# Recurrent chunks: the triangular factor T turned in 32x32 blocks by VectorE, first keys turned whole, own terms in their own banks, the identity added on GpSimd, and a new order of the steps

## What was changed

- Before, TensorE made T at each level by products of its own (and the first T by a product with the identity); VectorE masked it. After, TensorE makes only U at levels 0 to 3. VectorE turns the tile of U (for the first, L) in blocks of 32 x 32 into a buffer TR, drains, and writes the masked result into T, only in the columns that the level changes (half of them; the mask constant is kept at that width). Six T tiles exist, with the identity written once. T of the last level still comes from TensorE.
- ScalarE copies U at levels 0 to 3 only after VectorE has turned it.
- The first keys are turned by four whole 128x128 transposes in place of 32 products of 64 x 64.
- The own terms go to banks 2 and 3, which T used, and wait for the x products instead of G and QT; G and QT have banks 6 and 7 to themselves and wait for the chain before.
- GpSimd adds the identity to L in place of VectorE.
- The order of the steps is another, and decays, keys and ends are placed by direction.

```diff
@@ -77,7 +77,9 @@
             r, c = t[:, None] >> j, s[None, :] >> j
             same = (r >> 1) == (c >> 1)
             lev.append(same & ((r & 1) == 1) & ((c & 1) == 0) if d == 0 else same & ((r & 1) == 0) & ((c & 1) == 1))
-    put("level", np.concatenate([m | (t[:, None] == s[None, :]) for m in lev], 1))
+    def written(i):
+        return (s >> (i // 2)) & 1 == i % 2
+    put("level", np.concatenate([(m | (t[:, None] == s[None, :]))[:, written(i)] for i, m in enumerate(lev)], 1))
     put("reset", np.tile(np.arange(TOK // CH * (CH + 1)) % (CH + 1) != 0, (P, 1)))
 
...
-            Tt = [arena2(f"Tt{i}{l}", [P, 8, CH], off=(16 + 2 * i) * K1) for i in range(2)]
+            tail_end = 56 * K1 + 4 * 4 * (TOK // CH) * (CH + 1)
+            T34 = arena2(f"T34{l}", [P, 2, 8, CH], off=16 * K1)
+            T12 = place(f"T12{l}", [P, 2, 8, CH], at=at_wlo0)
+            T0 = arena(f"T0{l}", [P, 8, CH], off=54 * K1)
+            T5 = arena(f"T5{l}", [P, 8, CH], off=tail_end)
+            TR = arena(f"TR{l}", [P, 8, CH], off=tail_end + 2 * K1)
+            Tt = [T0[:], T12[:, 0], T12[:, 1], T34[:, 0], T34[:, 1], T5[:]]
             UT = arena2(f"UT{l}", [P, 8, CH], off=20 * K1)
             G = arena2(f"G{l}", [P, 8, CH], off=42 * K1)
...
@@ -1742,6 +1750,15 @@
             seen_both = const[:, a0:a0 + 4 * CH].rearrange("p (d n) -> p d n", d=2).unsqueeze(2) \
                 .to_broadcast([P, 2, 2, 2 * CH])
             levels = cc("level").rearrange("p (j d b) -> p j d b", j=6, d=2)
+
+            def written(ap, lv, way=4 * CH):
+
+                w = 1 << lv
+                return bass.AP(ap.tensor, ap.offset, [ap.ap[0], [way + w, 2], [CH, 4], [2 * w, CH // (2 * w)], [1, w]])
+
+            def level_mask(lv):
+                w = 1 << lv
+                return levels[:, lv].rearrange("p d (k w) -> p d k w", w=w).unsqueeze(2).to_broadcast([P, 2, 4, CH // (2 * w), w])
             ends_at = ltmp[:].rearrange("p a b -> p (a b)")
 
...
-            def T_at(d, r_):
-                return bank(2 + d)[:, CH * r_:CH * r_ + CH]
-
             def U_at(d, r_):
                 return bank(4 + d)[:, CH * r_:CH * r_ + CH]
 
-            def pe_turned_L(e, j):
-
-                wait(e, unit, 1, j, 1)
-                for d, r_, pi, dh, rp, tp in both_ways():
-                    ins = e.matmul(T_at(d, r_)[rp, :], MB[j % 2][rp, dh, 0, :], ident2[rp, :], start=True, stop=True)
-                ins.then_inc(T_made.sem, 1)
+            def T5_at(d, r_):
+                return bank(4 + d)[:, 4 * CH + CH * r_:4 * CH + CH * r_ + CH]
 
             def pe_level(e, j, lv):
 
-                def operands(dh, rp, tp):
-                    if lv == 0:
-                        return Tt[0][rp, dh, :], MB[j % 2][rp, dh, 0, :], rp
-                    src, out = (rp, tp) if lv % 2 else (tp, rp)
-                    return Tt[lv % 2][src, dh, :], UT[src, dh, :], out
-                wait(e, T_out, 6, j, lv + 1)
                 if lv:
+                    wait(e, T_out, 5, j, lv)
                     wait(e, U_out, 5, j, lv)
-                if lv < 5:
+                else:
+                    wait(e, T0_out, 1, j, 1)
+                    if j:
+                        wait(e, inverse, 1, j - 1, 1)
+                for at in (T5_at, U_at) if lv == 4 else (U_at,):
                     for d, r_, pi, dh, rp, tp in both_ways():
-                        t_, ut, out = operands(dh, rp, tp)
-                        ins = e.matmul(T_at(d, r_)[out, :], ut, t_, start=True, stop=True)
-                    ins.then_inc(T_made.sem, 1)
-                for d, r_, pi, dh, rp, tp in both_ways():
-                    t_, ut, out = operands(dh, rp, tp)
-                    ins = e.matmul(U_at(d, r_)[out, :], t_, ut, start=True, stop=True)
+                        src, out = (tp, rp) if lv % 2 else (rp, tp)
+                        t_, ut = Tt[lv][src, dh, :], UT[src, dh, :] if lv else MB[j % 2][src, dh, 0, :]
+                        l_, r = (ut, t_) if at is T5_at else (t_, ut)
+                        ins = e.matmul(at(d, r_)[out, :], l_, r, start=True, stop=True)
                 ins.then_inc(U_made.sem, 1)
 
...
-                    for d, hp, e_, pi, dh, re, rp, tp in quarters():
-                        a = (2 * d + hp) * CH
-                        e.matmul(bank(e_)[tp, a:a + CH], AR_of(j)[re, d, hp, 0, rp], ident2[re, :], start=True, stop=True)
+                    for d in range(2):
+                        for hp in range(2):
+                            e.transpose(bank(0)[:, (2 * d + hp) * P:(2 * d + hp + 1) * P], AR_of(j)[:, d, hp, 0, :], ident)
                 else:
                     wait(e, ab_out, 2, j, 2)
                     for d, r_, pi, dh, rp, tp in both_ways():
-                        e.matmul(bank(d)[tp, r_ * CH:r_ * CH + CH], MK[j % 2][rp, dh, 0, :],
+                        e.matmul(bank(0)[rp, dh * CH:(dh + 1) * CH], MK[j % 2][rp, dh, 0, :],
                                  vtok[rp, T[d], r_ * CH:r_ * CH + CH], start=True, stop=True)
                 for d in range(2):
                     for hp in range(2):
-                        ins = e.transpose(bank(d)[:, 256 + hp * P:256 + (hp + 1) * P], BK[:, d, hp, 2 + i, :], ident)
+                        ins = e.transpose(bank(1)[:, (2 * d + hp) * P:(2 * d + hp + 1) * P], BK[:, d, hp, 2 + i, :], ident)
                 ins.then_inc((turned_ab, turned_kw)[i].sem, 1)
 
             def pe_xa(e, j):
                 wait(e, kw_out, 2, j, 2)
                 wait(e, inverse, 1, j, 1)
                 if j:
-                    wait(e, y_added, 1, j - 1, 1)
+                    wait(e, G_out, 1, j - 1, 1)
...
+                    if has_y(j - 1):
+                        wait(e, QT_out, 1, j - 1 - first_y, 1)
                 for d, r_, pi, dh, rp, tp in both_ways():
                     a = r_ * 2 * CH
-                    ins = e.matmul(bank(6 + d)[rp, a:a + 2 * CH], UT[tp, dh, :], AW[j % 2][tp, dh, :, :],
+                    ins = e.matmul(bank(6 + d)[rp, a:a + 2 * CH], UT[rp, dh, :], AW[j % 2][rp, dh, :, :],
                                    start=True, stop=True)
                 ins.then_inc(xa.sem, 1)
 
@@ -1870,13 +1879,15 @@
                                    start=True, stop=True)
                 ins.then_inc(gq.sem, 1)
 
-            def chain_bank(j, pi):
-
-                return bank((2 if j == LAST else 6) + pi)
-
-            def own_at(d, hp, pi, re, what, j):
+            def read_before(e, j):
+
+                if j:
+                    wait(e, state, 2, j - 1, 2)
+                    wait(e, y_added, 1, j - 1, 1)
+
+            def own_at(d, hp, pi, re, what):
                 a = 4 * CH * what + (2 * d + hp) * CH
-                return chain_bank(j, pi)[re, a:a + CH]
+                return bank(2 + pi)[re, a:a + CH]
 
             def steps_of(step):
...
-                    wait(e, G_out, 1, j, 1)
-                    if has_y(j):
-                        wait(e, QT_out, 1, j - first_y, 1)
+                    wait(e, xa_out, 2, j, 2)
+                    read_before(e, j)
                 for hp, what, four in steps_of(step):
                     if what and not has_y(j):
...
                 T = [order[d][LAST] for d in range(2)]
                 MBj, MKj, AWj = MB[LAST % 2], MK[LAST % 2], AW[LAST % 2]
+                if part == 0:
+                    read_before(e, LAST)
                 for step in range(2):
...
-                        ins = e.matmul(own_at(d, hp, pi, re, what, j), l_, r_, start=False, stop=False,
+                        ins = e.matmul(own_at(d, hp, pi, re, what), l_, r_, start=False, stop=False,
                                        skip_group_check=True)
                 ins.then_inc(chain.sem, 1)
 
-            def act_decays(a, j):
+            def act_decays(a, j, d):
                 if j >= 2:
...
+                else:
+                    wait(a, T_out, 5, j, 5)
                 a.activation(UT[:].rearrange("p (d r) b -> p d r b", d=2), both_banks(2), ACT.Copy).then_inc(U_out.sem, 1)
 
             def act_turned(a, j, i):
                 out = (ab_out, kw_out)[i]
                 wait(a, (turned_ab, turned_kw)[i], 1, j, 1)
-                if i == 0:
-                    quarter = by_head(PW[0][:, :], 4 * CH).rearrange("p e (g b) -> p e g b", b=CH)
...
-                a.activation(dst, quarter, ACT.Copy).then_inc(out.sem, 1)
-                blocks = PW[0][:, :].rearrange("p (d n) -> p d n", d=2)[:, :, 256:512].rearrange("p d (g b) -> p d g b", b=CH)
-                dst = (MB[j % 2][:, :, 2, :], MK[j % 2][:, :, 0, :])[i].rearrange("p (d g) b -> p d g b", d=2)
-                a.activation(dst, blocks, ACT.Copy).then_inc(out.sem, 1)
+                for b, dst in ((0, AW[j % 2][:, :, i, :]), (1, (MB[j % 2][:, :, 2, :], MK[j % 2][:, :, 0, :])[i])):
+                    a.activation(dst, bank(b).rearrange("p (g b) -> p g b", b=CH), ACT.Copy).then_inc(out.sem, 1)
 
             def xa_block(d):
```

(172 more changed lines are left out.)

18 lines of the change are left out of this document (6 added, 12 removed).

## What the kernel has to compute

```python
def rwkv_scan(state0, terms, reverse, with_output):
    ...
    def step(S, inp):
        w_t, k_t, v_t, a_t, b_t = inp[-5:]
        sa = jnp.einsum('bhvk,bhk->bhv', S, a_t)
        S = S * w_t[:, :, None, :] + sa[..., None] * b_t[:, :, None, :] + v_t[..., None] * k_t[:, :, None, :]
        y_t = jnp.einsum('bhvk,bhk->bhv', S, inp[0]) if with_output else None
        return S, y_t
    S, ys = lax.scan(step, state0, xs, reverse=reverse)
...
def rwkv_mixer(lat, ctx, w0, w_up, a0, a_up, k_k, k_a, r_k, ln_g, ln_b, need_ctx_out):
    ...
    for d, reverse in ((0, False), (1, True)):
        ...
        s_ctx, y_c = rwkv_scan(state0, tc, reverse, need_ctx_out)
        _, y_l = rwkv_scan(s_ctx, tl, reverse, True)
    ...
```

## The kernel as it stood

| quantity | value |
|---|---|
| time, median of 3 runs | 2526.31 us (2522.22 to 2527.21) |
| the profiled execution's own time | 2527.36 us |
| its span in the trace | 2525.6 us |
| TensorE busy | 2353.5 us (93%) |
| VectorE busy | 1288.5 us (51%) |
| ScalarE busy | 961.5 us (38%) |
| GpSimd busy | 164.4 us (7%) |
| mean granted clock of TensorE | 0.981 |

### Profiler output for the unedited kernel

How to read it: one execution, slowest core, us unless ns; L and a number is a source line. 1 busy time by engine, 2 the same in 40 slices (tenths; PEclk the granted TensorE clock), 3 DMA queues, 4 the chain that set the end, 5 groups by cost and what they waited for, 6 DMA issues and landing times.

```text
span 2525.6 us, 46169 instructions
## 1 busy us (share of the span) xinstructions
PE 2353.5 (93%) x19240; PEld 1855.5 (73%) x19240; DVE 1288.5 (51%) x1949; ACT 961.5 (38%) x1603; POOL 164.4 (7%) x217
## 2 busy tenths in 40 slices
PE   6999999878989999887989989999999989999999
PEld 4777777777857766776766656888887667888887
DVE  4347643545364753544476664555424665555422
ACT  3225443334343444343355554322223554322222
POOL 0000000344000000144000000000000010000000
PEclk9999999899999999999999999999999999999999
DMA  7721112000112111100232212333333222333332
GB/s 268 258 84 34 34 39 59 19 4 12 59 34 75 42 43 55 43 4 12 59 92 59 59 42 67 92 92 99 96 93 111 61 65 75 90 93 99 96 92 80
DMA packets 300541, 182.49 MB, mean 72 GB/s; under 512 B 5290, under 2 KB 284476, under 8 KB 300236
## 3 DMA queue, kind: packets, MB, share of 16 engines
q1 hardware_dynamic: 286940, 150.50, 20.3%
q10 hardware_dynamic: 12480, 25.17, 2.8%
q0 software_dynamic: 944, 4.27, 0.5%
HBM read 177.80 MB, written 2.12 MB: 71 GB/s over the span
## 4 chain that ended last, share of the span: by engine, by line
PE 80%; DVE 9%; ACT 5%; DVEq 3%; issue 3%; ACTq 1%; DMA 0%; SPq 0%
PE PW L323 12%; PE PW L325 11%; PE PW L324 11%; PE PW L413 6%; PE PW L414 6%; PE PW L415 6%; PE PW L1224 2%; PE PW L1267 2%; PE PW L1806 1%; PE PW L1810 1%; DVE wlo L245 1%; PE PW L2980 1%; PE PW L980 1%; PE PW L598 1%; PE PW L1831 1%
## 5 line engine op out<-in xcount | busy, mean ns | idle before, releaser
L245 DVE TENSOR_TENSOR wlo<-wraw,whi 128x1024 fp32r<-128x1024 f32 (+1 forms) x272 | 329.4, 1211 | 378.6 <-ACT whi L238 355.9
L238 ACT ACTIVATE whi<-wraw 128x1024 fp32r<-128x1024 f32 (+1 forms) x272 | 283.6, 1043 | 267.7 <-PE PW L325 256.4
L413 PE MATMUL PW<-hhi,whi 128*128 128x512 f32 (+1 forms) x880 | 323.5, 368 | 11.8 <-DVEq L3189 7.0
L323 PE MATMUL PW<-hhi,whi 128*128 128x512 f32 (+1 forms) x824 | 315.5, 383 | 0.0
L324 PE MATMUL PW<-hhi,wlo 128*128 128x512 f32 (+1 forms) x824 | 315.0, 382 | 0.0
L325 PE MATMUL PW<-hlo,whi 128*128 128x512 f32 (+1 forms) x824 | 314.9, 382 | 0.0
L414 PE MATMUL PW<-hhi,wlo 128*128 128x512 f32 (+1 forms) x880 | 305.9, 348 | 0.0
L415 PE MATMUL PW<-hlo,whi 128*128 128x512 f32 (+1 forms) x880 | 305.7, 347 | 0.0
L413 PEld LDWEIGHTS PW<-hhi,whi 128*128 128x128 f32 x880 | 167.6, 190 | 57.1 <-issue 24.0
L414 PEld LDWEIGHTS PW<-hhi,wlo 128*128 128x128 f32 x880 | 167.9, 191 | 21.8 <-issue 3.3
L415 PEld LDWEIGHTS PW<-hlo,whi 128*128 128x128 f32 x880 | 167.4, 190 | 21.7
(11 more groups left out here) (478 smaller groups left out, 4210.2 us busy)
## 6 DMA issues: line engine op xcount, KB each, us to landing
wraw<-in_w_in SPq DMA_DIRECT2D x68, 512.0 KB, 3.9
mod_w<-in_mod_w ACTq DMA_DIRECT2D x12, 2048.0 KB, 10.9
wraw<-in_ffn_w_gate SPq DMA_DIRECT2D x44, 512.0 KB, 3.8
wraw<-in_ffn_w_up SPq DMA_DIRECT2D x44, 512.0 KB, 3.8
wraw<-in_ffn_w_down SPq DMA_DIRECT2D x32, 512.0 KB, 3.7
wraw<-in_attn_w_in SPq DMA_DIRECT2D x24, 512.0 KB, 3.7
wraw<-in_w_out SPq DMA_DIRECT2D x16, 512.0 KB, 3.7
wraw<-in_rg_w_in SPq DMA_DIRECT2D x16, 512.0 KB, 3.9
```

What stands on the lines that cost most here:

```text
L238: act.activation(whi[:, slot, 0:kb, :], wraw[:, slot, 0:kb, :], ACT.Copy).then_inc(S("w_hi"), 1)
L245: dve.tensor_tensor(wlo[:, slot, 0:kb, :], wraw[:, slot, 0:kb, :], whi[:, slot, 0:kb, :].bitcast(F32), ALU.subtract).then_inc(S("w_split"), 1)
L323: pe.matmul(acc, wh[:, k, :], rhi[:, k0 + k, s0:s1], start=a, stop=False)
L413: e.matmul(acc, whi[:, u % 2, k, :], rhi[:, k0 + k, s0:s1], start=k == 0, stop=False)
```

## Measured

Faster: a run takes 1.6% less time than it did.

The kernel after takes 2486.31 us (median of 4 runs, 2483.05 to 2488.66) against 2526.46 us before (4 runs): ratio 0.9844, 95% interval 0.9827 to 0.9861, or 40.2 us faster. The range of the prediction, 2470 to 2514 us, holds it; the predicted 2490 us is 3.7 us off.

A forecast was written before the change was run, and what follows sets the result against it. TensorE was taken to bound each slot of the scans: 23.4 - 3.6 = 19.8 us with its idle time unchanged, 36 us over ten slots, so 2526.3 - 36 = 2490 us, range 2470 to 2514 us.

The forecast's parts named there:

- The first step: Steady slot of about 23.4 us in the two scans: set by TensorE, busy 18.4 to 18.5 us, plus almost 5 us waiting.
- the other 5 us of the slot: Almost 5 us a slot in which TensorE waits for a neighbour or its own instructions; taken as unchanged.
- the product term: TensorE's work in each slot: products of T, turn of L and small key turns removed, whole transposes added; 3.6 us less.
- the two waiting terms: TensorE's waits in a slot, for neighbours and for its own instructions: almost 5 us together, forecast unchanged.
- The predicted 36 us: Saving over ten full slots of the scans, each going from 23.4 to 19.8 us.
- the level path of some 13 us: Six levels of a batch, about 2.1 us each with handovers; claimed to fit in a slot beside the other batch's work.
- The way to a slower kernel that the prediction named: In-order TensorE waits 0.8 us more for VectorE at 60 levels: 48 us against 36 saved, 2538 us; chance of slower 0.08.
- VectorE's bill: VectorE per slot: loses 4.8 us, gains 5.9 us (five transposes at 0.69, six half-tile masks at 0.41), about 12.1 us.
- GpSimd's addition: GpSimd gains one addition of a double-size tile per slot, 1.5 us, staying under 20 us.
- the own terms in their own banks: Own terms moved to their own banks in the scans: can shorten waits a little more; no size given.

## Looking back

### Why the prediction came true, and where its sum was off

The main cause: the scans ran at the pace of TensorE (a slot, from level 0 of one batch to level 0 of the next, took 23.3 us in the steady part of the first scan before and 18.4 us after), and the change took 160 small products of 64 x 64 (with their weight loads 320 instructions) from each of twelve batches, and 28 more where four whole turns replace 32 small ones; in return VectorE got five turns of 0.72 us a batch. Putting the same number of idle products back, with everything else of the change kept, took the kernel to 2525.8 us (beside the path of the levels) and 2529.8 us (in it), 1.0014 and 1.0017 times the 2523.3 us of the kernel before on the same chip, where the change alone is at 0.9844: without the removal of these products nothing of the gain in the whole time is left. In the ten slots alone 36 of the 44 us came back (180.9 us with the change, 216.6 and 216.8 with the products put back, 225.1 before). The other 8 us belong to the rest of the change, and in these two runs they were lost again outside the slots.

The first step, that TensorE and not VectorE, ScalarE or GpSimd sets a slot, was right. But the prediction counted one of TensorE's two costs. It took 3.6 us of product time from each slot and held the other 5 us of the slot fixed. The figures of four slots below are of the steady ones of the first scan, at a granted clock of 1.00 before and after.

- Product time fell by 2.9 us a slot, not 3.6 (73.7 to 62.2 us in four slots). The change also turned the layout of U: the product of U with the turned keys now uses two quadrants of the array where it used four, and so does the product of the key scores with the values. The groups of these lines in the four slots, first before, then after (busy us, mean ns), show 2.9 and 1.5 us more, 1.1 us a slot together, that no term of the sum had. That the use of two quadrants is the reason was not tried by itself:

```profile
L1861 PE MATMUL PW<-AW,UT 64*64 64x128 f32 x132 | 4.8, 274 | 0.0
L1847 PE MATMUL PW<-rvt,MK 64*64 64x64 f32 x128 | 2.9, 221 | 0.0
```

```profile
L1870 PE MATMUL PW<-AW,UT 64*64 64x128 f32 x128 | 7.7, 269 | 0.0
L1854 PE MATMUL PW<-rvt,MK 64*64 64x64 f32 x128 | 4.4, 218 | 0.0
```

- TensorE's waiting that no other engine explains fell by 1.65 us a slot (9.5 to 2.9 us in four slots). The four steady slots of the second scan show the same, 9.5 to 2.9 us. The prediction had it as unchanged; this is the term that was missed. Before, TensorE took 6215 matmuls and weight loads in 93.1 us, 66.8 a microsecond; with the small products put back, 67.0 and 67.1; after the change 63.8; with TensorE's time put back as 28 long products a batch in place of 160 small ones, 61.3. The kernels near 67 waited 8 to 10 us in four slots, the other two 2.9 and 0.6 us. (One trace leaves some 2 us open here: with the identity added by VectorE again and TensorE's work as in the kernel after, it was 5.0 us.) The kernel with the long products took 2510.6 us although TensorE was busy as long as with the small ones, 21.7 us over the kernel after against 43: about half of the gain is the time of the products and about half the number of instructions. The transfers show what the waiting is for. Queue 8 of the same stretches, before and after:

```profile
q8 instruction: 24, 0.39, 1.8%
```

```profile
q8 instruction: 18, 0.29, 1.5%
```

  that is 63 and 62 bytes per matmul or weight load: instructions are brought while the kernel runs, about 260 to a packet, and fewer were needed. TensorE also stops in the midst of 32 products of one step that wait for nothing new, here in the kernel before after four of them:

```profile
531.35 0.28 PE L1806 MATMUL PW<-Tt,UT 64*64 64x64 f32 x3
533.31 0.62 PE L1806 MATMUL PW<-Tt,UT 64*64 64x64 f32 x26 [1.69 <-issue]
```

  and it goes on 2.8 us after a packet of queue 8 began (530.52 us). So it is each time: all eight unnamed waits over 0.3 us in the four slots before, all four after and all twelve with the small products put back beside the levels end 2.2 to 3.0 us after the start of such a packet, and the packets come some 3.3 to 5 us apart. TensorE stood for instructions that were still on their way. What sets the pace of that supply was not tried.

- Together a steady slot lost 2.9 + 1.65 + 0.3 (less waiting on others) = 4.8 us where 3.6 were forecast: the product term came out 0.7 us short, and the two waiting terms, forecast as zero, gave 1.95. Over all ten slots it was 4.4 us each. The two slots of the second scan that make no outputs gained only 2.5 and 3.1 us (19.8 and 20.8 to 17.3 and 17.6), where TensorE is busy for just 13.7 us. Its waits in these two slots of the kernel after:

```profile
PE PW L1817 <- DVE T L2079: 4.3, 4, 1.3
PE PW L1817 <- ACT UT L2002: 1.5, 2, 1.0
PE PW L1838 <- DVE MB L2062: 1.1, 2, 0.6
```

  Of these 6.9 us, 5.8 are the path of the levels. The first slot of each scan gained more than any other, 5.3 and 5.4 us (21.7 to 16.4 and 16.3), and there the granted clock rose too. The first slot of the first scan, before and after:

```profile
479.04:500.77 21.73, 17.51 (x553) 16.20 (x553) 7.92 (x12) 7.08 (x16) 7.67 (x14) 0.77 0.01 3
```

```profile
480.25:496.64 16.39, 10.18 (x333) 8.90 (x332) 9.77 (x16) 7.07 (x17) 11.90 (x17) 0.92 0.02 3
```

  The prediction read the clock in steady slots only; how much of these 10.7 us is the clock and how much the 220 fewer products was not separated. Outside the ten slots 2.7 us were given back, and 44.2 less 2.7 is the 41.5 us of the spans. The predicted 36 us was near the 40.2 us measured in part because these errors offset each other.

One more step held only in part: that the level path of some 13 us "still fits in a slot beside the other batch's work". TensorE takes its steps in one order, and in four slots it stood 6.0 us for VectorE's masks and 1.2 us for ScalarE's copies of U, where before it had stood 3.3 us for those copies; its waits for the score masks and for QT, 6.1 us before, are gone. With each tile of U turned a second time, 38 us of path in all by estimate and no more work for TensorE, the kernel took 2516.2 us, 29.8 us over the kernel after. A steady slot took up about half of such a lengthening: four of them grew by 4.6 us where VectorE was busy 10.6 us longer, four others by 5.6 for 9.9. The first slots of the two scans grew by 10.1 us for eight turns, at granted clocks of 0.75 and 0.57 against 0.92, so part of the 29.8 us is not the path. The way to a slower kernel that the prediction named was real in its mechanism, and smaller. It forecast 0.8 us more waiting at each of 60 levels; the trace shows 0.75 us for the masks at each of eight levels in four slots, two of six per batch, where other steps in between did not cover it.

VectorE's bill was set too low in the masks. The turns took 0.72 us (0.69 estimated), near the 0.69 us of an addition of an equal tile. The Trainium skill, Vector Engine (DVE) Microarchitecture Reference, section 3.8 on the reshape front-end, has the 32 x 32 transpose sustain one element per cycle and lane; the trace agrees in that 512 elements cost a turn 0.72 us and an addition 0.69 us. The half-tile masks took 0.55 us on average where 0.41 was taken, and VectorE was busy 12.9 us a slot, not 12.1. GpSimd's addition took 1.09 us, not 1.5, and giving it back to VectorE changed nothing that can be seen (ratio 0.9845, interval 0.9815 to 0.9875, against 0.9844).

The prediction also remarked that the own terms in their own banks can shorten waits a little. In the four steady slots of the first scan TensorE's waits for the score masks and for QT, 6.1 us before, are gone after the change and stay gone with the products put back. Which of the new banks, the new order and the four whole turns the 8 us of the slots come from is not shown, nor whether the longer path through VectorE would do without the new order: no kernel had it in the old one.

### What to carry to other kernels

Where an in-order engine is the limit, count its instructions as well as its time: here many small products cost about as much again in supply as in work, and the sign of it in the profile was waiting that no engine explains and that ends 2.2 to 3.0 us after an instruction packet began. And an operation moved to an idle engine is paid in path length: slack is shown by what the limiting engine waits for at the handover, not by the idle share of the engine that takes the work over.

### What was not expected of the hardware

Some operations of VectorE grew long beside GpSimd. The timeline of the kernel after, around 573 us:

```profile
573.07 3.44 POOL L2285 TENSOR_TENSOR v<-v,z 128x1536 f32<-128x1536 f32 x1 [0.15 <-issue]
573.19 3.61 DVE L2116 TENSOR_TENSOR SH<-ST,ltmp 128x256 f32<-128x256 f32 x1
```

The decay of the state by VectorE, 0.42 us in the median, took 3.61 us and ended 0.3 us after GpSimd's product of two tiles. The half-tile masks of T are of the same kind: both inputs lie in SBUF, where the old masks read PSUM and took 0.69 us. They take 0.43 us in the median and up to 1.74 us. A long and a short one:

```profile
558.62 0.73 POOL L2038 TENSOR_TENSOR AR<-AR,r 128x256 f32<-128x256 f32 x1
558.82 0.81 DVE L2079 TENSOR_TENSOR T<-TR,const 128x256 f32<-128x256 f32 x1
559.62 2.56 POOL L2051 TENSOR_SCALAR BK<-BK,ltmp 128x128 f32<-128x128 f32 x4 [0.27 <-issue]
561.28 0.43 DVE L2079 TENSOR_TENSOR T<-TR,const 128x256 f32<-128x256 f32 x1
```

In the whole first scan the masks and decays that begin under a GpSimd operation with two tiles take up to 0.99 us, and the one of 3.61 us; those that lie beside its operations with one tile and a scalar take 0.42 to 0.49 us. The Trainium skill, SBUF — State Buffer, section "Who interferes with whom", has a VectorE instruction with two SBUF inputs contend with a GpSimd instruction that reads SBUF. The trace agrees for GpSimd's operations with two tiles; beside those with one tile and a scalar, which read SBUF too, it shows nothing of it, and here the measurement decides. The long masks stand right ahead of the products that TensorE waits for, so part of its 6.0 us there probably comes from GpSimd; how much was not tried.

The other was that 64 x 64 products with 4 moving columns took nearly the time of those with 64 (15.6 and 16.4 us for 640, the first in slots where the granted clock was 0.96 on average, the second at 1.00).
